# Turning attention probabilities by DMA instead of TensorE, and waiting for PSUM banks and V weights at first use

### What is the reference?

```python
D_MODEL, SEQ, MEM_LEN = 2048, 4096, 256
# per layer (one layer); widths: xa, ga, u, vb, gb, q, gc = 1024 each
mem_n = rmsnorm(mem, mem_norm)                        # (B, 256, D)
h = rmsnorm(x, norm_pre)                              # (B, S, D)
xa, ga, u, vb, gb, q, gc = split_cols(h @ w_in, ...)  # D -> 7168
k_m, v_m = split_cols(mem_n @ w_kv, ...)              # 4 heads of 256
ya = pool_mixer(xa, pool_w, pool_scale) * silu(ga)    # causal windows 2, 4, 8, 16
yb = spatial_gating(u, vb, ...) * silu(gb)            # 128x128 mixing per chunk and head group
yc = memory_cross_attention(q, k_m, v_m) * silu(gc)

def memory_cross_attention(q, k, v):
    s = einsum('bshd,bmhd->bhsm', qh, kh) * (1.0 / sqrt(256))
    p = softmax(s, axis=-1)                           # over 256 memory tokens
    return einsum('bhsm,bmhd->bshd', p, vh)

y = concat(rmsnorm(ya), rmsnorm(yb), rmsnorm(yc))     # (B, S, 3072)
x = x + rmsnorm(y @ w_out)
```

### What was edited?

The probabilities of each step are turned by one transposing DMA from SBUF to SBUF, issued by SyncE as soon as both halves are normalised and the buffer is free; the transposes on TensorE, the PSUM bank they took, VectorE's copy and the identity matrix are gone. The product with V waits for that DMA and reads its operand in another layout. Three waits move too: in the second token block of the first group, each PSUM bank is waited for where it is first written, and not all of them ahead of the block; the projection v waits for each quarter of its weights as it comes to it; and GpSimd issues each weight load of the attention stage when its own slot is free, and not when all four are.

```diff
-    pT = [place(f"pT{i}", o + (8 + 2 * i) * KB, [128, 2, 512], BF16) for i in range(2)]
+    pT = [place(f"pT{i}", o + (8 + 2 * i) * KB, [128, 4, 2, 128], BF16) for i in range(2)]
@@ TensorE, second token block of group 0
-        b4 = [banks.take(("A", 0, 1, s), None, True) for s in (2, 0, 1, 3)]
-        bs = [0] * 4
-        for (b, before), s in zip(b4, (2, 0, 1, 3)):
-            bs[s] = b
-            banks.tenant[b] = (v_tmp, ("xa", 0, s, 1) if s < 2 else ("gm", 1, s - 2))
-            if before:
-                pe.wait_ge(*before)
-        bx = seat(("ssx", 1), a_stat, ("ln", 1), True)
+        b4 = {s: banks.take(("A", 0, 1, s), (v_tmp, ("xa", 0, s, 1) if s < 2 else ("gm", 1, s - 2)), True)
+              for s in (2, 0, 1, 3)}
+        bs = [b4[s][0] for s in range(4)]
+        bx, bx_before = banks.take(("ssx", 1), (a_stat, ("ln", 1)), True)
         for p in range(2):
             for pc in range(2):
                 for s in range(2 * p, 2 * p + 2):
+                    if pc == 0 and b4[s][1]:
+                        pe.wait_ge(*b4[s][1])
                     a_proj(0, 1, s, bs[s], pc * 4, pc * 4 + 4, True)
                 if p == 0 and pc == 1:
+                    if bx_before:
+                        pe.wait_ge(*bx_before)
                     sums(1, 0, bx)
                     sums(1, 1, bx)
@@ TensorE, attention
-        def c_trans(n):
-            b = seat(("T", n), v_op, ("pT", n))
-            v = psbf(b).rearrange("p (m t) -> p m t", m=2)
-            pe.wait_ge(d_id, 0)
-            pe.wait_ge(v_op, ("pn", n, 1))
-            for q in range(4):
-                for mc in range(2):
-                    m = engine.transpose(v[:, mc, q * 128:(q + 1) * 128], pn[n % 2][:, q, mc * 128:(mc + 1) * 128], ident[:])
-            m.then_inc(*acc.up(("T", n)))
@@ c_pv(n)
-                pe.wait_ge(v_op, ("pT", n))
+                pe.wait_ge(d_pt[n % 2], n)
...
-                    m = mm(psb(b), lhsT=vmem[:, mc, c0:c0 + 128], rhs=pT[n % 2][:, mc, :], start=mc == 0, stop=mc == 1)
+                    m = mm(psb(b), lhsT=vmem[:, mc, c0:c0 + 128], rhs=pT[n % 2][:, :, mc, :], start=mc == 0, stop=mc == 1)
@@ v_half(t, hf)
-            for s in range(4):
-                pe.wait_ge(d_w[hfr * 4 + s], ("V", hf))
             for k in range(16):
+                if k % 4 == 0:
+                    pe.wait_ge(d_w[hfr * 4 + k // 4], ("V", hf))
@@ VectorE, c_soft(n), and c_turned(n) is gone
                 if n > 1:
-                    dve.wait_ge(acc, ("T", n - 2))
+                    dve.wait_ge(d_pt[pi], n - 2)
@@ GpSimd, weight loads of the attention stage
                 for s in range(4):
-                    pool.wait_ge(acc, ("C", n, 3))
+                    pool.wait_ge(acc, ("C", n, s))
                     load_w(key, s)
@@ SyncE
-        sp.wait_ge(v_op, ("q", 3, 1))
-        engine.dma_start(out=wf[:].rearrange("p h t -> p (h t)"), in_=sguw_d).then_inc(*d_wf.up(0))
...
+        for n in range(16):
+            if n > 1:
+                sp.wait_ge(acc, ("O", n - 2, 1))
+            sp.wait_ge(v_op, ("pn", n, 1))
+            engine.dma_start_transpose(out=pT[n % 2][:].rearrange("p q m t -> p (q m) t"),
+                                       in_=pn[n % 2][:].rearrange("p q m -> p (q m)")).then_inc(*d_pt[n % 2].up(n))
+            if n == 2:
+                engine.dma_start(out=wf[:].rearrange("p h t -> p (h t)"), in_=sguw_d).then_inc(*d_wf.up(0))
...
```

More of the change, by code:

```diff
@@ L148, in build @@
     npost_d = din("norm_post", [D])
-    ident_d = din("c_ident", [128, 128], BF16)
     trilT_d = din("c_trilT", [128, 128])
@@ L187, in build @@
     o_ones = o; o += 256
-    o_id = o; o += 256
     o_cinv = o; o += 256
@@ L198, in build @@
     ones = place("ones", o_ones, [128, 128], BF16)
-    ident = place("ident", o_id, [128, 128], BF16)
     cinv = place("cinv", o_cinv, [128, 4, 16], F32)
@@ L251, in psb @@
         return ps[:, b, lo:hi]
-    def psbf(b):
-        return ps[:, b, :].bitcast(BF16)
     def x_v(tb, pc):
@@ L299, in build @@
     d_xs = [mark(f"d_xs{i}", 16) for i in range(4)]
-    d_cp, d_xh, d_cinv, d_id = mark("d_cp", 16), mark("d_xh", 16), mark("d_cinv", 16), mark("d_ident", 16)
+    d_cp, d_xh, d_cinv = mark("d_cp", 16), mark("d_xh", 16), mark("d_cinv", 16)
+    d_pt = [mark(f"d_pt{i}", 16) for i in range(2)]
     d_pw, d_wf, d_msk, d_bsb = mark("d_poolw", 16), mark("d_sguw", 16), mark("d_tril", 16), mark("d_sgub", 16)
@@ L640, in tensor_program @@
                 c_proj(n + 1, 1)
-                c_trans(n)
             c_proj(n, 3)
@@ L1394, in vector_program @@
                 c_q(n + 1, 1)
-                c_turned(n)
                 c_out(n)
                 c_soft(n + 1)
-            else:
-                c_turned(n)
             if n == 2:
@@ L1847, in sync_program @@
         load_x(3, 1)
-        engine.dma_start(out=ident[:], in_=ident_d).then_inc(*d_id.up(0))
         sp.wait_ge(v_h, ("n", 2, 3))
@@ L1855, in sync_program @@
             engine.dma_start(out=xpm[i][:].rearrange("p k t -> p (k t)"), in_=memT_d[i]).then_inc(*d_xp[i].up("mem"))
-        sp.wait_ge(v_op, ("q", 3, 1))
-        engine.dma_start(out=wf[:].rearrange("p h t -> p (h t)"), in_=sguw_d).then_inc(*d_wf.up(0))
-        engine.dma_start(out=msk[:], in_=trilT_d).then_inc(*d_msk.up(0))
-        engine.dma_start(out=bsb[:].rearrange("p h t -> p (h t)"), in_=sgub_d.partition_broadcast(128)).then_inc(
-            *d_bsb.up(0))
+        for n in range(16):
[6 more added lines that the diff above has]
+                engine.dma_start(out=wf[:].rearrange("p h t -> p (h t)"), in_=sguw_d).then_inc(*d_wf.up(0))
+                engine.dma_start(out=msk[:], in_=trilT_d).then_inc(*d_msk.up(0))
+                engine.dma_start(out=bsb[:].rearrange("p h t -> p (h t)"), in_=sgub_d.partition_broadcast(128)).then_inc(
+                    *d_bsb.up(0))
         for n, (lo, hi) in enumerate(XC):
@@ L1984 @@
         "norm_post": f(norm_post)[0].reshape(D),
-        "c_ident": np.eye(128, dtype=np.float32).astype(ml_dtypes.bfloat16),
         "c_trilT": (np.arange(128)[:, None] <= np.arange(128)[None, :]).astype(np.float32),
```

### What does the profiler show before the change?

The page is one execution under the profiler, slowest core; times in us unless marked ns, Lnnn a source line. Parts: engine busy times, 40 slices in busy tenths (PEclk is TensorE's granted clock), DMA queues, the critical chain, the costliest instruction groups (busy, mean ns, idle before and its releaser), DMA issues.

```text
span 1254.0 us, 17195 instructions; the slowest of 8 cores (1246.4 to 1254.0 us)
## 1 busy us (share of the span) xinstructions
PE 1228.4 (98%) x6240; PEld 579.6 (46%) x6240; DVE 534.1 (43%) x897; ACT 434.7 (35%) x809; POOL 180.4 (14%) x219
## 2 busy tenths in 40 slices
PE   6899999999999999999999999999999999999997
PEld 2344455444444444444444444444444444444443
DVE  2677664456444444442322232232323146422366
ACT  2476622223454444443323222222223312322232
POOL 0022221101001121211001010101010102123032
PEclk8899999999999999999999999999999999999999
DMA  9953399220414040404003438545563649993596
GB/s 230 202 197 135 55 169 168 44 38 5 63 36 68 1 67 2 68 1 67 2 1 64 71 64 154 114 74 108 94 134 69 102 77 156 168 162 58 118 173 230
DMA packets 38097, 119.36 MB, mean 95 GB/s; under 512 B 7376, under 2 KB 15824, under 8 KB 34640
## 3 DMA queue, kind: packets, MB, share of 16 engines
q0 software_dynamic: 24256, 74.98, 37.3%
q1 hardware_dynamic: 13328, 43.09, 12.5%
q10 hardware_dynamic: 432, 0.20, 0.1%
HBM read 164.93 MB, written 28.31 MB: 154 GB/s over the span
## 4 chain that ended last, share of the span: by engine, by line
PE 94%; DMA 4%; DVE 1%; ACT 1%; issue 0%; SPq 0%; POOL 0%; DVEq 0%; ACTq 0%
PE ps L717 26%; PE ps L690 18%; PE ps L586 18%; PE ps L353 16%; PE ps L664 8%; DMA arena<-xT 3%; DMA arena<-wst 1%; PE ps L598 1%; PE ps L551 1%; PE ps L560 1%; PE ps L379 1%; PE ps L620 1%; PE ps L336 1%; PE ps L609 1%; PE ps L695 1%
## 5 line engine op out<-in xcount | busy, mean ns | idle before, releaser
L717 PE MATMUL ps<-arena 128*128 128x512 bf16 x1528 | 330.1, 379 | 0.0
L353 PE MATMUL ps<-arena 128*128 128x512 bf16 x1024 | 235.6, 385 | 13.4 <-DVE arena L1118 6.9
L717 PEld LDWEIGHTS ps<-arena 128*128 128x128 bf16 x1528 | 149.3, 98 | 179.8
L586 PE MATMUL ps<-arena 128*128 128x512 bf16 x1024 | 226.5, 379 | 0.0
L690 PE MATMUL ps<-arena 128*128 128x512 bf16 x1024 | 226.2, 379 | 0.0
L1481 DVE SCALAR_TENSOR_TENSOR arena<-ps,arena 128x512 f32<-128x512 f32 x127 | 94.9, 750 | 162.9 <-PE ps L717 160.4
L353 PEld LDWEIGHTS ps<-arena 128*128 128x128 bf16 x1024 | 100.9, 99 | 136.2 <-issue 22.0
L832 ACT ACTIVATE arena<-arena 128x512 bf16<-128x512 f32 x96 | 68.8, 717 | 255.0 <-DVE arena L1469 173.7
L586 PEld LDWEIGHTS ps<-arena 128*128 128x128 bf16 x1024 | 99.3, 98 | 113.4
L690 PEld LDWEIGHTS ps<-arena 128*128 128x128 bf16 x1024 | 98.2, 98 | 113.6
L664 PE MATMUL ps<-arena 128*128 128x512 bf16 x512 | 112.7, 383 | 2.6 <-DMA arena<-wst 2.6
(11 more groups left out here) (126 smaller groups left out, 888.9 us busy)
## 6 DMA issues: line engine op xcount, KB each, us to landing
arena<-wst POOLq DMA_DIRECT2D x120, 512.0 KB, 13.7
arena<-xT SPq DMA_DIRECT2D x16, 1024.0 KB, 14.7
out<-arena POOLq DMA_DIRECT2D x11, 1024.0 KB, 13.0
arena<-x SPq DMA_DIRECT2D x4, 1024.0 KB, 9.7
out<-arena SPq DMA_DIRECT2D x8, 512.0 KB, 6.7
arena<-memT SPq DMA_DIRECT2D x2, 1024.0 KB, 5.9
arena<-norm_post SPq DMA_DIRECT2D x1, 1024.0 KB, 9.9
arena<-x SPq DMA_DIRECT2D x4, 256.0 KB, 18.6
```

Of the source, the lines that this page charges most:

```text
L353: m = mm(psb(b), lhsT=w_slot(g, s, k), rhs=hT[:, k, tb * 512:(tb + 1) * 512], start=k == 0, stop=k == 15)
L586: m = mm(psb(b), lhsT=ring[:, r, k, :], rhs=hT[:, k, tb * 512:(tb + 1) * 512], start=k == 0, stop=k == 15)
L717: m = mm(psb(b), lhsT=yT[:, br * 8 + k, t * 128:(t + 1) * 128], rhs=wo[s][:, k, :], start=k == 0, stop=k == 7)
```

### How long did it take before?

| what | before |
|---|---|
| median of 3 runs | 1256.34 us (1252.26 to 1437.37) |
| the profiled execution | 1255.5 us |
| its span, slowest core (7) | 1254.0 us |
| spans of the eight cores | 1246.4 to 1254.0 us |
| TensorE busy | 98% |
| VectorE, ScalarE, GpSimd busy | 43%, 35%, 14% |
| the software DMA queue's share of 16 engines | 37.3% |
| the hardware DMA queue's share | 12.5% |

### What was expected?

TensorE, busy for 98% of the span, was taken to bound the kernel. Transposes, bank waits, V-weight waits and stalls beside weight loads summed as 1256 - 9.6 - 5 - 4 + 6 = 1243 us, range 1228 to 1300.

### Did it help?

The kernel now needs 0.94% more time.

The changed kernel takes 1268.35 us, median of 6 runs, against 1255.61 us before: ratio 1.0094, 95% interval 1.0068 to 1.0119, so it is slower by about 12 us.

What follows compares the result with a forecast made beforehand.

Steps and rivals of the forecast that it cites:

- The transposes' own time: Eight transposes in each of 16 attention steps: removing them saves 0.60 us of TensorE per step, 9.6 us in all.
- The transposing DMA in a quiet step: Between last normalised half and product with V: 256 KB DMA lands in 3 to 6 us, window 7.5 us, no stall.
- The weight loads across the window: Attention steps 3, 7 and 11: weight loads, 12 to 14 us each to land, cause 2 us stall per step, 6 us.
- dark case: Attention: transposing DMA takes 12 us, TensorE stalls 4.5 us in 15 steps, lower clock behind; 1310 us or above.
- The waits at first use: Second token block: bank waits at first use win 5 us; V weights: earlier loads and quarter waits win 4 us.
- The way to the other side: Attention: many small packets make the DMA take 12 us, not 6; 1310 us or above; slower by over 2%: 0.25.
- the term for the collision: Attention steps 3, 7 and 11: weight loads overlapping the transposing DMA's window add 6 us of stall together.

### Why was the prediction wrong?

The kernel was forecast at 1243 us and took 1268.35. The main cause: four of the sixteen transposing DMAs are issued some 3 us after three weight loads of 512 KB each. They get hardly anything through the DMA engines until those loads run out, land after 9.7 to 13.0 us instead of 3.1, and TensorE stands still for the product with V: 22.0 us in four stalls on the slowest core. A plain DMA of the same size and pieces in place of the transposing one, which leaves out the turning, gave nearly the same loss (1265.65 us, ratio 1.0079 to the kernel before); with the weight loads moved off it and nothing else changed, the stalls were gone and the kernel took 1242.57 us (ratio 0.9891).

Point by point:

- **The transposes' own time.** Forecast 0.60 us of TensorE per step, 9.6 us in all. Quiet steps went from 16.00 us to 15.55 us (products with V at 344.22 and 359.77 us), so 0.45 us per step and 7.2 us in all: the 0.60 us read from the weight-load row held pipeline overlap; the matmul row, from the start of the transposes at 411.58 to the next projection at 412.03 us, gives 0.45. In the kernel with the plain copy and the loads moved off it, which has no stall, the fifteen steps between the first product with V and the end of the attention took 6.7 us less than before on every core (241.75 us against 248.45). Right in kind, too large by a third.
- **The transposing DMA in a quiet step.** Forecast 3 to 6 us from issue, inside a window of 7.5 us, no stall. It took 3.0 to 3.2 us in most steps and 5.6 us at most, with no stall; a plain copy took 2.9 us in pieces of 256 bytes and 2.3 us in pieces of 2 KB. The Trainium skill ("Advanced Engine Details and Errata", section "X-Bar Transpose (TRN2)") calls these transfers as fast as regular DMAs; by 3.1 us against the 2.9 us of the small pieces the traces agree where the engines are free, against the 2.3 us of the large pieces they do not quite.
- **The weight loads across the window: the step that failed.** The collision was named, in steps 3, 7 and 11, and priced at 2 us each, 6 us together. It measured 4.77, 5.48 and 2.51 us, and step 15, which was left out, 9.21 us: 22.0 us. The price was a guess; the loads' own landing time in the page of the kernel before (13.7 us in the median), less a head start of 3 us, would have pointed to some 10 us. In steps 3, 7 and 11 the transposing DMA landed some 1 us after the last of the three loads ahead of it. Two things in the diff were not priced. It issues each load when its own slot is free, so that three of the four now start in their own step, 3 us ahead of the transposing DMA. And step 15 has no next step's projections in it: its DMA is issued at 572.8 us and the product is due at 576.8, a window of 4.0 us and not of 7. The fourth load of that step is issued 1 us behind it, and the two end together: the load lands at 585.2 us, the transposing DMA at 585.8.
- **What the stalls cost beside themselves.** Forecast nothing in the likely case. From the first product with V to the last sum of squares of this branch TensorE went from 248.45 us (335.07 to 583.52 in the kernel before) to 271.43 us (328.67 to 600.10), 23.0 us more. With 22.0 us of stalls and 6.7 us of transposes gone, 7.7 us are left over. Most of them are slower matmuls behind three of the stalls: up to the next landmark these stretches are 1.7, 2.5 and 2.9 us longer behind the stalls of steps 3, 7 and 15 than without a stall. The granted clock is 1.00 from 396 to 400 us, the higher of its two levels (2.4 GHz), and right behind the first stall, from 380 to 384 us, it is 0.57, near the lower (1.2 GHz). Behind the shortest stall, the 2.51 us of step 11, the clock stayed at 1.00 and nothing was lost. The prediction used this cost for its dark case alone. The two stretches in the view of windows of the changed kernel (the last three numbers are the granted clock, the DMA share and GB/s):

```profile
380.00:384.00 4.00, 3.75 (x14) 1.98 (x15) 2.21 (x5) 1.73 (x3) 0.00 (x0) 0.57 0.47 79
396.00:400.00 4.00, 3.95 (x23) 2.20 (x23) 1.77 (x3) 1.53 (x3) 0.00 (x0) 1.00 0.00 0
```

- **The waits at first use.** Forecast 9 us. With these edits alone, the transposes left on TensorE, the kernel took 1249.22 us (ratio 0.9942 to before, interval 0.9926 to 0.9959), 7.0 us less. In the whole change the parts ahead of and behind the attention came to 10.9 us less on the slowest core. Why that is more than with the waits alone was not traced. Right in kind and near in size.
- **The way to the other side.** The prediction looked for a transposing DMA that is too slow in all steps, by its many small packets. It was too late in four steps, by what was ahead of it. A plain copy with an eighth of the packets still landed after 9.7 us at most, beside 2.3 us in the median, and the kernel with it took 1255.33 us in its one execution: the loads ahead give most of the delay, the packet count a smaller part, though one that falls wholly behind the deadline. The range reached up to 1300 us for this other mechanism; that the measured time lies inside it is no merit of the working.

By landmarks, the slowest core of each kernel: up to the first product with V 6.4 us won, the attention 23.0 us lost, the rest of the kernel 4.5 us won (from the last sum of squares of the branch to the end 670.5 us before and 666.0 after): 12.1 us lost, the difference of the two spans. The sum with the measured terms is 1254.0 - 10.9 - 6.7 + 22.0 + 7.7 = 1266.1 us; the term for the collision, 6 us, was short by 23.7.

The issue time of the loads is the other half of the cause. With the plain copy and the four loads put back behind the last projection of their step, the ratio to the kernel before was 0.9933 (0.9913 to 0.9953): faster than before, with stalls of 4.2 us and less in steps 4, 8 and 12 and none in step 15. The early loads do no harm while TensorE turns the probabilities (0.9942), and the small DMA costs less than it brings while the loads are late (0.9933); the two together give 1.0079. Fewer loads at a time, spread over more steps, were not tried. That was shown with the plain copy; with the transposing DMA itself neither the separated nor the late loads were tried, and that it would gain as much rests on its equal landing time in quiet steps and the near equal loss beside the loads (1.0094 and 1.0079).

How the later transfer shares the DMA engines is seen in the trace of the kernel with the plain copy in small pieces: 43 packets of the copy beside 152 of the weights in the 4 us from 371 us on, all of them in the second half, then 104 beside 103 in the next 2 us, then 839 beside 74 while the loads run out. The Trainium skill ("DMA: Bandwidth & Descriptors", section "Queues, rings and completion order") says that a DMA engine goes round its queues packet by packet, a packet holding several descriptors. The middle stretch, 104 beside 103, agrees with it; the records do not show how they are grouped. By that alone the two queues would share from the start, and here they do not. What stays open is why the copy gets nothing in the 4 us after its issue when loads are under way, whether these were issued 3 or 7.7 us earlier and whatever the size of its pieces.

### What carries over to other kernels?

Before a short transfer is put on the path between two engines, look at what the other queues have under way in the microseconds ahead of its issue; price it, if it goes in small pieces, not by its quiet landing time but by the time until that backlog has run out, and compare this with its window in every step, the last one too, where less work may fill it. Where bulk loads have slack, issue them on the short transfer's completion: with the plain copy that was worth 23 us of 1266. A stall of a few microseconds on TensorE should be priced together with the slower matmuls behind it; here they added about a third to the 22.0 us, behind stalls of 4.77 us and more, and nothing behind one of 2.51 us.

### What did the runs show of the hardware that was not expected?

- 256 KB from SBUF to SBUF, turned or in pieces of 256 bytes, land in 3.1 and 2.9 us; in pieces of 2 KB in 2.3 us. Eight times the pieces cost 0.6 us when the DMA engines are free.
- Beside three weight loads issued 3 us earlier, the same transfers land in 9.7 to 13.0 us (turned), 10.2 to 13.4 us (small pieces) and 8.6 to 9.7 us (large pieces). Beside four loads issued 7.7 us earlier the small pieces still take 8.6 to 10.6 us.
- Such a transfer first gets no packet through for about 4 us, then one for each packet of the weights (104 beside 103 in 2 us), and with small pieces most of it (839 of 1040 packets) only as the loads run out.
- Cores of one chip with the same program differ in what this costs: 11.0 us of stalls on core 6, 22.0 us on core 4, with spans of 1250.0 and 1266.1 us. In each of the pairs 0 and 1, 2 and 3, 4 and 5, 6 and 7 one core has 11.0 to 14.8 us and the other 16.7 to 22.0 us; the cause was not looked for.
